# Head sums of a sample indexer in four column groups, and its key chunks in a ring of six loaded by three engines

### Which function is being tuned?

```python
# DEC_BATCH = 8, DEC_SEQ = 8, PAST_LEN = 2048, PAGE_SIZE = 128, IDX_HEADS = 16, IDX_DIM = 128
def index_scores(qi, ki, wi):
    s = jnp.einsum('bqhe,bse->bqhs', qi, ki, preferred_element_type=jnp.float32) * (IDX_DIM ** -0.5)
    return jnp.einsum('bqhs,bqh->bqs', jax.nn.relu(s), wi.astype(jnp.float32))

# in sparse_attn_sample:
    ik_past = cache_idx_k[layer, page_table].reshape(B, past, IDX_DIM)
    ik_all = jnp.concatenate([ik_past, ki], axis=1)
    sc = index_scores(qi, ik_all, wi)
    sc = jnp.where((jnp.arange(L)[None, :] <= qpos[:, None])[None], sc, -jnp.inf)
    _, idx = lax.top_k(sc, topk)
```

### Which lines change?

The head sums of the past keys are no longer one matmul per chunk with 64 output rows. After all five scores of a sequence, four matmuls with 32 weight columns each write to four row groups (0, 32, 64, 96) of one PSUM bank, bank 2 for sequences 0 to 3 and bank 3 for 4 to 7, and one more small matmul sums the heads for the new keys. They stand behind the transposes of the next sequence. The ring of relu results has four places, and another buffer holds the new keys' result. The key chunks go through a ring of six buffers; chunk k is loaded by SyncE, GpSimd or ScalarE as k mod 3 is 0, 1 or 2, with page numbers loaded to registers beforehand. VectorE copies the sums out in eight pieces, and slot S_K no longer waits for them; slot S_K + 1 does.

The core of the diff:

```diff
+IRING, IKRING = 4, 6
+N_IK = 4 * DB
...
+        def index_pages(eng, k):
+            return [eng.value_load(pages[0:1, n:n + 1], min_val=0, max_val=n_phys - 1) for n in range(4 * k, 4 * k + 4)]
+        def index_chunks(issuer):
+            return range(issuer, N_IK, 3)
...
+        ikraw = in_c("ikraw", [P, IKRING, 4 * HD])
+        ikT = in_c("ikT", [P, 2, PAST])
+        irelu = in_c("irelu", [P, IRING, 512])
...
+        inew = in_m("inew", [P, 2, DT])
...
 # SyncE
-            with sp.Fori(0, IH // 2) as i:
-                for j in range(2):
-                    slot(2 * i + (S_QI + j), j, columns(win_v, i * (2 * P) + (C_QI + j * P)))
+            numbers = {}
+            for s in range(S_QI, S_K):
+                slot(s, s % 2, columns(win_v, in_col(s)))
+                if s == S_QI:
+                    sp.wait_ge(pages_in, 16)
+                if s - S_QI < len(index_chunks(0)):
+                    numbers[3 * (s - S_QI)] = index_pages(sp, 3 * (s - S_QI))
...
+            for k in index_chunks(0):
+                if k == 6:
                     for s in (S_K, S_K + 1):
                         slot(s, s % 2, columns(win_v, in_col(s)))
+                if k >= IKRING:
+                    sp.wait_ge(ik_turned, k - IKRING + 1)
+                for j, pg in enumerate(numbers[k]):
+                    sp.dma_start(ikraw[:, k % IKRING, j * HD:(j + 1) * HD],
+                                 cache_idx_k[0, bass.ds(pg, 1), :, :].rearrange("o p d -> p (o d)")
+                                 ).then_inc(ik_in[k % IKRING], 16)
...
 # GpSimd
+            for k in index_chunks(1):
+                if k == 7:
                     low(S_K, 0)
-                    low(S_K + 1, 1)
...
+            low(S_K + 1, 1)
...
 # TensorE
+            def turn_index_keys(b):
+                for c in range(4):
                     n = 9 * b + c
                     wait_work(n)
-                    pe.wait_ge(ik_in[c], 64 * (b + 1))
+                    k = 4 * b + c
+                    pe.wait_ge(ik_in[k % IKRING], 64 * (k // IKRING + 1))
...
+            def score_index(b):
                 for c, (o, w) in enumerate(CH):
...
-                    if c:
-                        add_heads(c - 1)
-                add_heads(4)
+            def add_heads(b):
+                pe.wait_ge(is_relu, 5 * b + 5)
+                if b == 0:
+                    pe.wait_ge(psum_read, S_K)
+                first = b * NS + QUAD * (b // 4)
+                for c in range(4):
+                    nc.tensor.matmul(PS[QUAD * c:QUAD * (c + 1), 2 + b // 4, 0:512], wrow[:, first:first + QUAD],
+                                     irelu[:, (4 * b + c) % IRING, :], start=(b % 4 == 0), stop=(b % 4 == 3),
+                                     skip_group_check=True)
+                nc.tensor.matmul(PS[0:NS, 4, 0:DT], wrow[:, b * NS:(b + 1) * NS], inew[:, b % 2, :],
+                                 start=(b == 0), stop=(b == DB - 1), skip_group_check=True).then_inc(is_summed, 1)
+            for b in range(DB):
+                turn_index_keys(b)
+                if b:
+                    add_heads(b - 1)
+                score_index(b)
+            add_heads(DB - 1)
+            mm(S_K, S_K, 0)
             pe.wait_ge(ss_copied, 1)
-            mm(S_K, S_K, 0)
             mm(S_K + 1, S_K + 1, 1)
...
 # ScalarE
+            def index_load(k):
+                if k >= IKRING:
+                    act.wait_ge(ik_turned, k - IKRING + 1)
+                for j, pg in enumerate(numbers[k]):
+                    act.dma_start(ikraw[:, k % IKRING, j * HD:(j + 1) * HD], ...
...
+                if S_QI < s <= S_QI + len(index_chunks(2)):
+                    k = 3 * (s - S_QI - 1) + 2
+                    numbers[k] = index_pages(act, k)
+                if s == S_K - 2:
+                    for k in index_chunks(2):
+                        if k < IKRING:
+                            index_load(k)
...
                             act.wait_ge(is_scored, m + 1)
...
+                            dst = irelu[:, k % IRING, :] if c < 4 else inew[:, b % 2, :]
+                            nc.scalar.activation(dst, PS[:, 5 + n % 3, 0:w], ACT.Relu,
                                                  scale=IDX_SCALE).then_inc(is_relu, 1)
+                            if c == 3:
+                                for k in index_chunks(2):
+                                    if 4 * b + IKRING <= k < 4 * b + 4 + IKRING:
+                                        index_load(k)
...
 # VectorE
-                    v.tensor_copy(ikT[:, b % 2, PAST:NKEY], kiT[:, SEQ + b * DT:SEQ + (b + 1) * DT]
-                                  ).then_inc(ik_new, 1)
-                dve.wait_ge(is_summed, 5 * DB)
-                v.tensor_copy(sscore[:, 0:PAST].rearrange("p (c n) -> p c n", c=4), PS[0:NS, 0:4, :])
+                dve.wait_ge(is_summed, DB)
+                for half in range(2):
+                    for c in range(4):
+                        v.tensor_copy(sscore[QUAD * half:QUAD * (half + 1), c * 512:(c + 1) * 512],
+                                      PS[QUAD * c:QUAD * (c + 1), 2 + half, :])
```

More of the change, by code:

```diff
@@ L215, in build @@
         in_c = Place(OFF_C)
-        ikraw = in_c("ikraw", [P, 4, 4 * HD])
-        ikT = in_c("ikT", [P, 2, NKEY])
-        irelu = in_c("irelu", [P, 3, 512])
+        ikraw = in_c("ikraw", [P, IKRING, 4 * HD])
+        ikT = in_c("ikT", [P, 2, PAST])
+        irelu = in_c("irelu", [P, IRING, 512])
+        assert in_c.offset <= OFF_M
         in_c = Place(OFF_C)
@@ L395, in build @@
         raw_in = [sem(f"raw_in{i}") for i in range(2)]
-        ik_in = [sem(f"ik_in{i}") for i in range(4)]
+        ik_in = [sem(f"ik_in{i}") for i in range(IKRING)]
         k_in = [sem(f"k_in{i}") for i in range(KRING)]
@@ L425, in build @@
             sem("idx_scored"), sem("idx_relu"), sem("idx_added"), sem("qis_copied"))
-        ik_turned, ik_copied, ik_new, is_scored, is_relu, is_summed = (
-            sem("ik_turned"), sem("ik_copied"), sem("ik_new"), sem("is_scored"), sem("is_relu"), sem("is_summed"))
+        ik_turned, ik_copied, is_scored, is_relu, is_summed = (
+            sem("ik_turned"), sem("ik_copied"), sem("is_scored"), sem("is_relu"), sem("is_summed"))
         ss_copied, mask_ready = sem("ss_copied"), sem("mask_ready")
@@ L566, in _ @@
             sp.dma_start(x_keep, XT[:, :, :].rearrange("p k n -> p (k n)")).then_inc(x_kept, 16)
-            with sp.Fori(0, IH // 2) as i:
-                for j in range(2):
-                    slot(2 * i + (S_QI + j), j, columns(win_v, i * (2 * P) + (C_QI + j * P)))
+            numbers = {}
[5 more added lines that the diff above has]
+                    numbers[3 * (s - S_QI)] = index_pages(sp, 3 * (s - S_QI))
             sp.wait_ge(x_kept, 16)
-            sp.wait_ge(pages_in, 16)
             for f in (KT - 4, KT - 1):
                 sp.wait_ge(*low_of(0, f))
-            for b in range(DB):
-                if b == 1:
+            for k in index_chunks(0):
+                if k == 6:
                     for s in (S_K, S_K + 1):
                         slot(s, s % 2, columns(win_v, in_col(s)))
[L579 to L587, removed]
+                if k >= IKRING:
[4 more added lines that the diff above has]
+                                 ).then_inc(ik_in[k % IKRING], 16)
             for first, col in ((S_K + 2, C_K + 2 * P), (S_Q, C_Q)):
@@ L592, in _ @@
                         slot(2 * i + (first + j), j, columns(win_v, i * (2 * P) + (col + j * P)))
-            sp.wait_ge(is_summed, 5 * DB)
+            sp.wait_ge(is_summed, DB)
             sp.dma_start(staterow[:, :], state_pool[0].rearrange("b t c -> (b t) c")).then_inc(state_in, 16)
@@ L773, in _ @@
             low(1, 1)
-            with pool.Fori(0, IH // 2) as i:
-                for j in range(2):
-                    low(2 * i + (S_QI + j), j)
             pool.wait_ge(pages_in, 16)
+            numbers = {}
+            for s in range(S_QI, S_K):
+                low(s, s % 2)
+                if s - S_QI < len(index_chunks(1)):
+                    numbers[3 * (s - S_QI) + 1] = index_pages(pool, 3 * (s - S_QI) + 1)
             pool.wait_ge(x_kept, 16)
@@ L781, in _ @@
                 pool.wait_ge(*low_of(0, f))
-            for b in range(DB):
-                if b == 1:
+            for k in index_chunks(1):
+                if k == 7:
                     low(S_K, 0)
-                    low(S_K + 1, 1)
[L786 to L794, removed]
+                if k >= IKRING:
+                    pool.wait_ge(ik_turned, k - IKRING + 1)
+                for j, pg in enumerate(numbers[k]):
+                    pool.dma_start(ikraw[:, k % IKRING, j * HD:(j + 1) * HD],
+                                   cache_idx_k[0, bass.ds(pg, 1), :, :].rearrange("o p d -> p (o d)")
+                                   ).then_inc(ik_in[k % IKRING], 16)
+            low(S_K + 1, 1)
             with pool.Fori(1, (S_POOL - S_K) // 2) as i:
@@ L955, in _ @@
```

(51 more changed lines are left out.)

### What did one profiled run look like?

The page is one execution under the profiler, slowest core; times in us unless marked ns, Lnnn a source line. Parts: engine busy times, 40 slices in busy tenths (PEclk is TensorE's granted clock), DMA queues, the critical chain, the costliest instruction groups (busy, mean ns, idle before and its releaser), DMA issues.

```text
span 3010.4 us, 58315 instructions
## 1 busy us (share of the span) xinstructions
PE 2920.4 (97%) x23619; PEld 2766.7 (92%) x23619; DVE 1772.1 (59%) x2331; ACT 950.3 (32%) x1349; POOL 363.9 (12%) x149
## 2 busy tenths in 40 slices
PE   6999899999999998999899999999999999999998
PEld 5999369999977776999899999999999999999998
DVE  5555349789654444115877777777777743333344
ACT  4222212211144444223433333433433322212133
POOL 4333323333300001332000000000000000000000
PEclk8999999999999999999899999999999999999999
DMA  6322233333389999631333323323233343334332
GB/s 216 84 70 70 77 82 98 103 96 91 101 313 404 403 404 353 194 104 52 120 101 104 115 99 117 101 99 119 99 110 109 98 141 101 115 97 120 116 119 92
DMA packets 400474, 421.93 MB, mean 140 GB/s; under 512 B 12232, under 2 KB 351545, under 8 KB 398321
## 3 DMA queue, kind: packets, MB, share of 16 engines
q1 hardware_dynamic: 385829, 407.89, 41.4%
q10 hardware_dynamic: 12436, 7.62, 0.8%
q0 software_dynamic: 2048, 4.20, 0.5%
HBM read 384.83 MB, written 35.06 MB: 139 GB/s over the span
## 4 chain that ended last, share of the span: by engine, by line
PE 80%; DMA 3%; DVE 2%; SPq 0%; issue 0%; ACT 0%; DVEq 0%; ACTq 0%
PE PS L1275 32%; PE PS L836 20%; PE PS L1305 19%; DMA kpage<-in_cache_k 3%; PE PS L1098 3%; PE PS L1125 2%; PE PS L1159 1%; PE PS L1119 1%; PE PS L1183 0%; PE PS L1086 0%; PE PS L1139 0%; DVE MC L2257 0%; PE PS L1065 0%; PE PS L1000 0%; DVE X L2252 0%
## 5 line engine op out<-in xcount | busy, mean ns | idle before, releaser
L1275 PE MATMUL PS<-MC,hl 128*128 128x288 f32 x7392 | 987.9, 296 | 6.7 <-DVE hl L2163 4.3
L1275 PEld LDWEIGHTS PS<-MC,hl 128*128 128x128 f32 x7392 | 986.2, 189 | 8.0 <-DVE hl L2163 4.5
L1305 PE MATMUL PS<-GHL,w2hl 128*128 128x288 f32 x4224 | 564.1, 296 | 4.6 <-DVE GHL L2357 4.6
L1305 PEld LDWEIGHTS PS<-GHL,w2hl 128*128 128x128 f32 x4224 | 563.3, 189 | 5.3 <-DVE GHL L2357 5.3
L836 PE MATMUL PS<-HH,wh 128*128 128x288 f32 (+1 forms) x2112 | 463.0, 301 | 14.7 <-DVE HL L1847 4.5
L836 PE MATMUL PS<-HH,wl 128*128 128x288 f32 (+1 forms) x2112 | 454.5, 297 | 0.0
L836 PE MATMUL PS<-HL,wh 128*128 128x288 f32 (+1 forms) x2112 | 454.0, 297 | 0.0
L1618 ACT ACTIVATE hl<-fraw 128x1024 fp32r<-128x1024 f32 x264 | 280.0, 1061 | 465.1 <-PE PS L1275 349.5
L761 POOL TENSOR_TENSOR wl<-raw,wh 128x2048 fp32r<-128x2048 f32 x66 | 303.8, 4603 | 612.7 <-ACT wh L1342 599.6
L2163 DVE TENSOR_TENSOR hl<-fraw,hl 128x1024 fp32r<-128x1024 f32 x264 | 327.0, 1239 | 77.2 <-ACT hl L1618 71.5
L836 PEld LDWEIGHTS PS<-HH,wh 128*128 128x128 f32 (+1 forms) x2112 | 340.3, 188 | 25.3 <-issue 9.7
(11 more groups left out here) (207 smaller groups left out, 2379.5 us busy)
## 6 DMA issues: line engine op xcount, KB each, us to landing
kpage<-in_cache_k SPq DMA_DIRECT2D x128, 512.0 KB, 7.5
vpage<-in_cache_v SPq DMA_DIRECT2D x128, 512.0 KB, 7.3
raw<-in_w_in SPq DMA_DIRECT2D x50, 1024.0 KB, 5.7
fraw<-in_w_gate SPq DMA_DIRECT2D x22, 2048.0 KB, 8.0
fraw<-in_w_up SPq DMA_DIRECT2D x22, 2048.0 KB, 8.1
w2raw<-in_w_down SPq DMA_DIRECT2D x64, 704.0 KB, 4.8
raw<-in_w_out SPq DMA_DIRECT2D x16, 1024.0 KB, 6.0
h_keep<-sg SPq DMA_DIRECT2D x22, 576.0 KB, 2.8
```

The source lines that it names most:

```text
L1275: last = nc.tensor.matmul(out, weights[:, w, k * P:(k + 1) * P], MC[i][:, h, k, :], start=(i in (0, 1, 3, 4) and k == 0 and w + h == 0), s ...
L1305: last = nc.tensor.matmul(pair(t)[:, n, :], w2hl[t % 2][:, w, f * P:(f + 1) * P], GHL[q % 2][:, h, f, n * HALF:(n + 1) * HALF], start=(f = ...
```

### How long did it take before?

| what | value |
|---|---|
| median time of three runs | 3015.59 us |
| the profiled execution: its own time, its span | 3012.18 us, 3010.4 us |
| TensorE matmul busy, over the span | 2920.4 us (97%) |
| VectorE, ScalarE, GpSimd busy, over the span | 1772.1, 950.3, 363.9 us |
| first transpose of the sample indexer | 312.93 us |
| first matmul of slot S_K behind it | 410.75 us |
| median time from issue to landing of one page of indexer keys | 1.8 us (issued by SyncE), 2.1 us (by GpSimd) |

### What was predicted before the run?

TensorE, in order and busy nearly throughout, was taken to bound the sample indexer. Savings of 25 us (head sums), 2.45 (copy wait) and about 7 (page waits), 34 gross, less 16 for ScalarE, gave 18: 2998 us, range 2984 to 3008.

### Faster or slower?

The kernel now needs 0.88% less time.

| | before | after |
|---|---|---|
| median of four runs | 3014.87 us | 2987.66 us (2986.41 to 2989.68) |
| ratio to before | | 0.9912, 95% interval 0.9895 to 0.9929 |
| the profiled execution: its own time, its span | 3012.18, 3010.4 us | 2989.68, 2988.0 us |
| first transpose of the sample indexer | 312.93 us | 307.30 us |
| first matmul of slot S_K | 410.75 us | 384.07 us |

A forecast was written before the change was run, and what follows sets the result against it.

The forecast's parts named there:

- the head sums in four column groups: TensorE in the sample indexer: matmuls of 32 columns into four row groups overlap, 10.5 us in all, saving 25 us.
- The wait for the sums' copy: TensorE before slot S_K: the wait of 2.45 us goes, since S_K uses other banks.
- Loads: Key pages of the sample indexer: three issuers and a deeper ring mostly remove page waits and slow clock, about 7 us.
- What ScalarE gives back: Issues between fourth and fifth relu delay transposes: about 10 us shows at 0.55 us each, late landings some 6, together 16.
- the start of the stage was taken as fixed: Sample indexer: savings were counted within the 97.8 us from first transpose to slot S_K, with no term ahead of it.
- Gross gain inside the stage: Sample indexer, before ScalarE's give-back: 34 us saved from head sums, copy wait and page waits; scores and transposes stay.

### Why was the prediction right in direction and too small in size?

The prediction was 2998 us (2984 to 3008), 18 us gained; the kernel took 2987.66 us, 27.2 us gained. The time lies in the range, near its lower end. The change touches the sample indexer, here called the stage: TensorE's work from the first transpose of its keys to slot S_K, the first projection slot behind it.

**The main cause: the head sums in four column groups.** It was said that four matmuls of 32 output columns, each writing to its own group of PSUM rows, overlap, as they do in attention, and save 25 us. With the sums in a row, the one copy and the wait for it before slot S_K that this layout brings, and all else as changed, the kernel took 3014.32 us, as slow as before the change; less that wait (2.45 us) it is 24.2 us more than the changed kernel, for the sums and the slow clock that came with them. Four groups took 1.07 us a sequence and the same four in a row 3.62 us. This term held, and it is the main part of the 27.2 us: without it nothing of them is left. In the Trainium skill, "TensorE: Matmul & The Clock Gate", Measured speedup vs the span model, three column groups of N=512 gave 2.38 times. Here four gave 3.62/1.07 = 3.4 times, which agrees in kind; no run here has three groups.

**The wait for the sums' copy.** It was said that its 2.45 us go, and they went: slot S_K follows the last sum at once.

**Loads.** It was said that three issuers and six buffers take away most of the page waits and the slow clock behind them, about 7 us. With the loads of before in the changed kernel (two issuers, a ring of four, page numbers read at the issue) the time was 2997.97 us, 10.3 us more, with 17.5 us of waits for pages. What was not seen is how near the old loads were to the bottleneck: GpSimd issued a page every 1.15 us and SyncE one every 1.1 us, each eight to a sequence, so some 9 us, while TensorE took 10.46 us for a sequence. TensorE could not have become much faster on them.

**What ScalarE gives back.** It was said that its DMA issues, placed between the fourth relu and the fifth, delay the transposes that need the fifth's PSUM bank, for 16 us in all: 10 for the issues, at 0.55 us each, and 6 for pages that land late. The mechanism held and the size nearly: an issue took 0.46 to 0.50 us (1.83 us for four, 4.01 for eight), and with the issues moved ahead of the first relu the kernel took 2969.40 us, so they cost 18.3 us. But the parts were other than forecast. The waits for the small relu came to 10.1 us, as said, and those for pages to 1.9, not 6; the rest is slow clock, which the sum left out. The pauses of 3.1 and 3.2 us were followed by sums of 1.72 and 1.94 us instead of 1.07 and, behind the second, scores of 4.71 us instead of 3.70, and two pauses of 1.0 us in the same sequence by sums of 1.91 us; the excess of all such rows is about 6 us, and the granted clock fell to 0.83 and 0.78 in the ten microseconds around the two long pauses, a mean over time at the 2.4 and at the 1.2 GHz level, where it is 1.00 with the issues moved.

**The step that failed: the start of the stage was taken as fixed.** The change also moves one GpSimd operation, which computes the low part of the weights of slot S_K + 1 (the slot after S_K), behind the key loads, and the prediction gave it no term. Before, TensorE stood idle for 5.41 us ahead of the stage, behind a VectorE add of 4.83 us. The add had started 0.28 us after that GpSimd operation of 4.50 us and ended 0.6 us after its end. After the change the add takes 0.76 us and the first transpose comes 5.6 us earlier. With that GpSimd operation alone put back, the add took 4.84 us again, the first transpose came at 312.95 us as before the change, and the kernel took 2994.03 us, 6.4 us more; its four runs spread over 12 us, but in its trace slot S_K begins 5.3 us later with the stage as long as in the changed kernel. The trace thus shows VectorE's add held up until GpSimd ends. The Trainium skill, "SBUF — State Buffer", SBUF: two separate sides, describes such a lock: a VectorE operation with two SBUF inputs and a GpSimd operation that reads SBUF share a pair of ports, and the one that comes second is blocked for the whole of the first. The rows agree: 0.6 us, the time from GpSimd's end to the add's, is close to the 0.76 us of the add alone.

**Gross gain inside the stage.** The saving ahead of what ScalarE gives back was put at 34 us and is about 40: with ScalarE's issues out of the way the stage took 57.6 us (307.50 to 365.06) against 97.8. Part of the difference is that a sequence fell by 3.4 us (10.46 to 7.06), and not by the 3.1 that 25 us in eight sequences make: the scores of the past keys, now back to back, also shrank, to 3.70 us a sequence from 1.98 + 1.12 + 1.12 = 4.2 us in pieces between the sums. Part is that the page waits were worth more than 7 us: they came to 7.9 us before the change, and slow rows behind the longest to about 2.5 more, and 0.3 us of such waits are left. Part is slow clock at the start of the stage, 0.66 granted from 310 to 320 us before, 1.00 after: its first 16 transposes took 3.67 us before and 2.10 after. With the GpSimd operation put back they took 2.10 us too, behind the same pause of 5.41 us, so this last part, 1.6 us, is not shown to come from the change.

So 40 less 19 in the stage and 5.6 ahead of it make the 26.7 us by which S_K begins earlier. The 9 us by which the gain was put too small are the 5.6 ahead of the stage and a gross gain put some 6 us too low, less 3 us that ScalarE gave back beyond the forecast; the two kinds of miss partly cancelled.

### What carries over to other kernels?

Matmuls of at most 32 output rows that stand in a row are worth putting into different groups of PSUM rows (here 1.07 us instead of 3.62 for four), but then ask what feeds them: here the old loads would have kept 10 of the 27 us. An engine that lends its queue to DMA issues pays for them in its own order, so put them where it waits anyway, not ahead of a small operation that another engine needs: that alone was worth 18 us here, about two thirds of what the whole change brought. And when an operation is moved on an engine that looks unimportant, look at what ran beside it, for a VectorE operation that is several times as long as its like, as 4.83 us against 0.76 here, may be waiting for something.

### What did the runs show of the hardware that was not expected?

- The issue of a DMA with its page number in a register took 0.46 to 0.50 us on ScalarE and 0.57 us on GpSimd; with the number read at the issue, GpSimd took 1.15 us and SyncE 1.08 to 1.10 us.
- A VectorE add of two SBUF inputs (128x576) took 0.76 us alone and 4.83 us beside a GpSimd operation with SBUF inputs. In the changed kernel the adds of two earlier slots took 4.94 and 4.95 us, each beside such an operation of 4.60 us; TensorE did not wait for them.
- Behind a pause of TensorE of 3.1 us stood rows at nearly twice their length (1.97 instead of 1.09 us for eight transposes). Behind single pauses of 0.93 and 0.99 us the rows kept their length. Two pauses in one sequence went either way: behind 0.93 and 0.92 us the head sums took 1.07 us, behind 0.99 and 0.98 us they took 1.91.
